# A hybrid encoder layer on eight cores: group 1's normalisation of v moved, and the last group's final scaling read from PSUM

## The chip, the cores and the metric

The kernel runs on all 8 cores of one Trainium2 chip. Each core does the same work on its own share of the batch, with no exchange between cores. The metric is the device time in microseconds of the slowest core.

The names used below: PE is TensorE (matrix multiplies), DVE is VectorE, ACT is ScalarE, POOL is GpSimd, SP is SyncE, which here only starts DMA transfers. Every engine works through its own queue strictly in order and waits at semaphores for the others.

## The reference

One layer over `x` (32 prompt sequences of 2048 positions, 1024 wide, and 16 short sample sequences of 16 positions), cut to what matters:

```
mod = silu(c) @ w_ada + b_ada ; shift, scale, gate = split(mod)
h   = rmsnorm(x, norm_g) * (1 + scale) + shift
z   = h @ w_in                       # u | v | ga | q | f | i | gb, 512 columns each
v   = layernorm(v, ln_v_g, ln_v_b)
sp  = (masked w_sp, 128 x 128 per channel group) applied to v over positions, + b_sp
a   = u * sp * silu(ga)
q, k, log f from q and f ; o, S = chunked linear recurrence of 4 heads (state 128 x 128)
b   = rmsnorm(o, gnorm_g) * silu(gb)
x   = x + gate * (concat(a, b) @ w_out)
y   = rmsnorm(x, g_final) * (1 + scale_f) + shift_f     # the final norm
```

Outputs are y of prompt and sample, the final states of both, and the normalised v rows of the sample.

## The kernel before

A core has 4 prompt sequences and 2 sample sequences. The prompt positions are worked in 16 groups of 512 positions (group g belongs to sequence g // 4); the two samples form group 16, `NP`, padded to 64 rows. Iteration `it` (functions `pe_iter`, `act_iter`, `dve_iter`, `pool_iter`) takes three groups at once: g = it is projected (v, f, q, gb, ga, u, i in this order), p = it - 1 goes through attention, state, output projection and residual, q = it - 2 through the final norm and out. The tail (`pe_tail` and its fellows) does this for p = 15, q = 14 and the samples. All orders are written out by hand, one program per engine; there is no planner.

**PSUM** has 8 banks of 128 x 512 fp32. `take` hands them out in turn, skips those that are held (`keep=True`, until `let_go`), and makes PE wait until the last reader of the bank's former content is done. So a bank's next use depends on how many are held.

**The v path of a group.** PE writes the four tiles of v into four banks (`pe_v`). DVE takes their statistics (`dve_bn`, L1260 and L1261), POOL makes the reciprocal deviation (`pool_rsv`, LNV at L1590, RSV at L1594), DVE the negative mean times it (`dve_nb`, L1269), and ACT writes the normalised tiles to VH (`act_vh`, L896). That last step frees the four banks. For group 1, `pool_rsv` stands in POOL's queue in iteration 0, between heads 1 and 2 of `pool_kq` (KI at L1659, QD at L1661). After the four v tiles and one f tile of group 1, PE does 16 products of 6 rows for the modulation (`pe_modf`, units 0 to 3), whose second bank is that of v tile 0 of group 1, and then f tile 1 and the transposes of KI (`pe_tk`).

**Per head h of group 0**: ACT `act_ln` (L935), DVE `dve_scan` (L1384), ACT `act_e` (two exponentials, L950 and L951, and DEC), POOL `pool_kq`. In iteration 0 the scans and exponentials of heads 2 and 3 come last.

**The tail on DVE** (`dve_tail`): masks and state of group 15; scans of the sample; then `dve_fin` (L1287, the final scaling, for q = 14 in tiles X and p = 15 in tiles Win, here called XL), `dve_smp_u` (L1493), four `dve_rn` (L1395 and L1396, MIXB), `dve_smp_sp` (L1501), residuals `dve_xr` (L1416) of the eight output halves, and the sample's steps. `dve_fin` multiplies a 128 x 1024 tile in SBUF by a column RSTD and by the row GF, also in SBUF. POOL adds the row SHF to each tile (`pool_y`, L1612); the last tile alone is added on DVE (`dve_yl`, L1488). SP stores each tile (`sp_y`). PE's tile `i` of the sample takes the bank of the sample's `u`, which `dve_smp_u` frees; when `i` is done, SP loads the last two residual tiles XL 2 and 3 (L1897) over the weights of that section.

Of the kernel before, what the change touches and what calls it, by code (L numbers as in the profile page):

```python
# [7 lines left out]
AF = mybir.ActivationFunctionType  # L8
# [3 lines left out]
NSEQ = 4  # L12
# [46 lines left out]
def build():  # L59
# [213 lines left out]
    s_out, s_outs, s_xg, s_xr, s_ss2 = sig("s_out", 8), sig("s_outs", 0, 2), sig("s_xg", 0, 4), sig("s_xr", 8), sig("s_ss2", 4, 1)  # L273
    s_ln2, s_rst2, s_fin, s_y = sig("s_ln2", 1, 1, 4), sig("s_rst2", 1, 1, 4), sig("s_fin", 4, 1), sig("s_y", 4, 1, 3)
    s_yd = sig("s_yd")
# [449 lines left out]
    def pe_tail(pe):  # L725
# [26 lines left out]
        pe_smp_sp(pe)  # L752
        pe_out_b(pe, p, (2, 3))
        pe_out_done(p)
        pe_smp_att(pe)
# [239 lines left out]
    def act_iter(act, it):  # L995
# [6 lines left out]
        act_f(act, g, 0)  # L1002
        act_vh(act, g)
        for h in (1, 2, 3):
# [55 lines left out]
        act_kk(act, g, 3)  # L1060
        act_e(act, g, 2)
        act_e(act, g, 3)

# [37 lines left out]
    def act_smp_so(act):  # L1101

        for n in range(2):
# [3 lines left out]
            i.then_inc(s_so.sem, 1)  # L1107

    def act_tail(act):
        g, p, q = NP, NP - 1, NP - 2  # L1110
# [27 lines left out]
        act_ib(act, g, 0)  # L1138
        act_so(act)
        act_sq2(act, p, 0)  # L1140
        act_rst2(act, p, 0)
# [139 lines left out]
    def dve_fin(dve, q, t):  # L1281
        if not live(q) or t >= GR[q].NT:
            return
        TS = GR[q].TS
        if t == 0:
            dve.wait_ge(d_gf.sem, 16 * NSEQ + 32 if GR[q].smp else 16 * (q // 4 + 1))
        nc.vector.scalar_tensor_tensor(xr(q, t), xr(q, t), rst2v(q)[:TS, t:t + 1], GFS if GR[q].smp else two(GF[:]), ALU.mult, ALU.mult)._wait_ge(  # L1287
            s_rst2.sem, s_rst2.at(q, t) if q == NP - 1 else s_rst2.done(q)).then_inc(s_fin.sem, 1)
# [129 lines left out]
    def dve_iter(dve, it):  # L1418
        g, p, q = it, it - 1, it - 2
        s0_ = 0 if it == 1 else -1  # L1420
        for t in range(4):
            if t == 2:
                dve_fin(dve, q, 0)
            dve_bn(dve, g, t)
        dve_nb(dve, g)
        dve_modr(dve, it, 0)
# [49 lines left out]
        dve_h(dve, g + 1, 3)  # L1476
        dve_tp(dve, it)
        dve_scan(dve, g, 2)
        for i in range(4):
            dve_xr(dve, p, i)  # L1480
# [3 lines left out]

    def dve_yl(dve):

        q, t = NP - 1, 3
        nc.vector.tensor_tensor(xr(q, t), xr(q, t), two(SHF[:]), ALU.add)._wait_ge(s_fin.sem, s_fin.at(q, t)).then_inc(s_yd.sem, 1)  # L1488
# [33 lines left out]
    def dve_tail(dve):  # L1522
        g, p, q = NP, NP - 1, NP - 2
        for h in range(4):
            dve_att(dve, p, h)
        for n in range(4):
            dve_st(dve, p, n)
        dve_bn(dve, g, 0)
        dve_fin(dve, q, 0)
        dve_nb(dve, g)  # L1530
        for h in range(4):
            dve_scan(dve, g, h)
        dve_fin(dve, q, 1)
        dve_smp_u(dve)
        dve_rn(dve, p, 0)
        dve_rn(dve, p, 1)
        dve_fin(dve, q, 2)
        dve_rn(dve, p, 2)
        dve_rn(dve, p, 3)
        dve_fin(dve, q, 3)  # L1540
        dve_smp_sp(dve)
        dve_xr(dve, p, 0)
        dve_xr(dve, p, 1)
        dve_smp_att(dve)
        dve_xr(dve, p, 2)
        dve_xr(dve, p, 3)
        dve_xr(dve, p, 4)
        dve_fin(dve, p, 0)
        dve_smp_og(dve)
        dve_xr(dve, p, 5)  # L1550
        dve_fin(dve, p, 1)
        dve_smp_rn(dve)
        dve_xr(dve, p, 6)
        dve_fin(dve, p, 2)
        dve_xr(dve, p, 7)
        dve_st(dve, g, 0)
        dve_st(dve, g, 1)
        dve_xr(dve, g, 0)
        dve_xr(dve, g, 1)
        dve_fin(dve, p, 3)  # L1560
        dve_yl(dve)
        dve_fin(dve, g, 0)
        dve.wait_ge(d_shf.sem, 16 * NSEQ + 32)
        nc.vector.tensor_tensor(xr(g, 0), xr(g, 0), SHFS, ALU.add)._wait_ge(s_fin.sem, s_fin.at(g, 0)).then_inc(s_yd.sem, 1)
# [210 lines left out]
    def pool_tail(pool):  # L1775
# [9 lines left out]
        pool_y(pool, q, 0)  # L1785
        pool_y(pool, q, 1)
        pool_sbf(pool, g, 0)
        pool_sbf(pool, g, 1)
        pool_vf(pool)
        pool_smp_kq(pool)  # L1790
        pool_smp_mixa(pool)
        pool_y(pool, q, 2)
        pool_y(pool, q, 3)
        for t in range(3):
            pool_y(pool, p, t)

# [108 lines left out]
    def sp_y(sp, q, t):  # L1905
        if not live(q):
            return
        if GR[q].smp:
            sp.wait_ge(s_yd.sem, 2)
            sp.dma_start(out=ys[0:16, :], in_=XS[0:16, :]).then_inc(d_smo.sem, 16)  # L1910
            sp.dma_start(out=ys[16:32, :], in_=XS[32:48, :]).then_inc(d_smo.sem, 16)
            return
        if q == NP - 1:
            sp.wait_ge(s_yd.sem if t == 3 else s_y.sem, 1 if t == 3 else s_y.at(q, t))
            sp.dma_start(out=yp[q * 512 + t * 128:q * 512 + (t + 1) * 128, :].rearrange("p (j c) -> p j c", j=2), in_=XL[t]).then_inc(d_xl[t].sem, 16)
            return
# [40 lines left out]
    def sp_program(sp):  # L1957
# [95 lines left out]
        sp_x(sp, NP - 1, (2, 3))  # L2053
        sp_y(sp, NP - 2, 1)
        sp.wait_ge(s_vf.sem, 3)
        sp.dma_start(out=vso[0:16, :], in_=VHF[0:16, :]).then_inc(d_smo.sem, 16)
        sp.dma_start(out=vso[16:32, :], in_=VHF[32:48, :]).then_inc(d_smo.sem, 16)
        sp_kt(sp, NP)
        sp.wait_ge(s_so.sem, NSEQ)
        sp.dma_start(out=spo[NSEQ - 1].rearrange("h d v -> d h v"), in_=ST[0][:]).then_inc(d_spo.sem, 16)  # L2060
# [90 lines left out]
```

## Time and profile before

| | |
|---|---|
| time, median of 3 runs | 1228.8 us (1206.66 to 1228.99) |
| profiled execution | 1205.61 us |
| its spans, first to last instruction, 8 cores | 1199.4 to 1203.5 us |
| PE busy | 1152.7 us, 96% |
| DVE busy | 860.2 us, 72% |
| ACT busy | 749.3 us, 62% |
| POOL busy | 624.1 us, 52% |
| DMA | 181.27 MB moved, mean 151 GB/s |

The span is of one core; the profiled execution's own time is some 2 us above the longest of them. Busy shares say how much an engine worked over the whole run; where the time is lost must be read from the waits of the engine that is nearly always busy, PE, and at the two ends of the run, where it is not. The detailed rows are of core 1, whose span is 1203.5 us.

### The profile page before, as it was taken

To read this page: it belongs to the slowest core of one execution; us is meant where nothing else is said; L and a number is where in the kernel's file an instruction comes from. 1 tells how busy PE (TensorE), PEld (TensorE's weight loads), DVE (VectorE), ACT (ScalarE), POOL (GpSimd) and SP (SyncE) were. 2 spreads that over 40 slices of the span, in tenths; PEclk is the share of its full clock that TensorE was granted. 3 is DMA by queue.
4 is the path that set the end of the run, shared out by engine and by line. 5 is a ranking of instruction groups with operands and counts; after the bars stand their busy time and mean duration, and the time that the engine had idled before them with its cause. 6 is when DMAs were issued, how large, how long until landed. Compare 5 with 4: busy or idle time off the path is not lost.

```text
span 1202.8 us, 20277 instructions; the slowest of 8 cores (1199.4 to 1203.5 us)
## 1 busy us (share of the span) xinstructions
PE 1152.7 (96%) x6391; PEld 557.7 (46%) x6391; DVE 860.2 (72%) x1225; ACT 749.3 (62%) x1279; POOL 624.1 (52%) x536
## 2 busy tenths in 40 slices
PE   6797999999999999999999999999999999999985
PEld 2343444544444454544444454544445454544442
DVE  2527587777767676777767686777767686775688
ACT  1257366575757776575757776575767776574773
POOL 3315326555556555655556545654556545655474
PEclk9899999999999999999999999999999999999988
DMA  9999638343436795344436785354436785351386
GB/s 205 178 206 193 157 109 176 126 120 123 123 107 204 198 221 122 119 112 138 123 99 207 202 213 130 106 120 144 123 95 206 209 215 127 103 123 61 92 194 199
DMA packets 166173, 181.27 MB, mean 151 GB/s; under 512 B 124972, under 2 KB 129068, under 8 KB 164920
## 3 DMA queue, kind: packets, MB, share of 16 engines
q1 hardware_dynamic: 161296, 157.92, 46.9%
q0 software_dynamic: 4752, 22.02, 10.5%
q8 instruction: 55, 0.90, 0.3%
q14 instruction: 46, 0.38, 0.1%
q10 hardware_dynamic: 24, 0.05, 0.0%
HBM read 135.34 MB, written 35.45 MB: 142 GB/s over the span
## 4 chain that ended last, share of the span: by engine, by line
PE 86%; DVE 7%; issue 3%; ACT 1%; POOL 1%; DMA 1%; DVEq 0%; ACTq 0%; POOLq 0%; SPq 0%
PE bank L352 86%; DVE Win L1287 1%; DVE XU L1238 1%; DVE MIXB L1396 1%; DVE X L1287 1%; DVE EE L1384 1%; DVE WOG L1279 0%; DVE ST L1335 0%; DMA KT<-KI 0%; ACT JUNK L845 0%; DVE KT L1395 0%; POOL KI L1659 0%; ACT JUNK L829 0%; DVE KI L1358 0%; DVE Win L1416 0%
## 5 line engine op out<-in xcount | busy, mean ns | idle before, releaser
L352 PE MATMUL bank<-HT,Win 128*128 128x512 bf16 (+1 forms) x2720 | 583.7, 368 | 0.7 <-DVE MIXB L1221 0.6
L352 PEld LDWEIGHTS bank<-HT,Win 128*128 128x128 bf16 x2720 | 249.8, 98 | 275.8 <-issue 4.0
L352 PE MATMUL bank<-Win,HT 128*128 128x512 bf16 (+1 forms) x1048 | 239.1, 381 | 4.9 <-DVE SG L1493 3.0
L1612 POOL TENSOR_TENSOR X<-X,SHF 128x1024 f32<-128x1024 f32 x60 | 167.1, 2795 | 83.4 <-DVE X L1287 83.4
L1647 POOL TENSOR_TENSOR MIXA<-SG,KI 128x512 bf16<-128x512 f32 x64 | 97.2, 1519 | 135.4 <-DVE KI L1358 135.4
L352 PEld LDWEIGHTS bank<-Win,HT 128*128 128x128 bf16 (+1 forms) x1048 | 100.8, 98 | 118.6 <-issue 8.1
L1238 DVE SCALAR_TENSOR_TENSOR XU<-XU,RSTD,GB 128x1024 f32<-128x1024 f32 (+1 forms) x63 | 122.8, 1951 | 34.9 <-POOL RSTD L1583 34.9
L1659 POOL TENSOR_TENSOR KI<-TH,EE 128x512 bf16<-128x512 f32 x64 | 83.2, 1299 | 84.1 <-ACT EE L951 79.6
L352 PE MATMUL bank<-WOG,MIXA 128*128 128x512 bf16 x512 | 124.6, 381 | 0.6 <-DVE Win L1416 0.6
L352 PE MATMUL bank<-WOG,MIXB 128*128 128x512 bf16 x512 | 123.7, 379 | 0.0
L1335 DVE SCALAR_TENSOR_TENSOR ST<-ST,DP,bank 128x128 f32<-128x128 f32 x240 | 67.6, 344 | 46.4 <-PE bank L352 35.7
L1661 POOL TENSOR_TENSOR QD<-Q,EE 128x512 bf16<-128x512 f32 x64 | 97.3, 1520 | 0.0
L1416 DVE TENSOR_TENSOR X<-bank,X 128x512 f32<-128x512 f32 x120 | 76.8, 679 | 25.9 <-PE bank L352 25.9
L1343 DVE TENSOR_TENSOR SG<-bank,SG 128x512 f32<-128x512 f32 x64 | 43.7, 683 | 69.4 <-PE bank L352 69.4
L1251 DVE TENSOR_TENSOR XU<-XU,SHB 128x1024 bf16<-128x1024 f32 (+1 forms) x63 | 90.7, 1442 | 2.4 <-ACT SHB L790 0.8
L1384 DVE TENSOR_TENSOR_SCAN EE<-EE,BM 128x520 f32<-128x520 f32 x64 | 85.1, 1331 | 1.7 <-ACT EE L935 1.7
L1631 POOL TENSOR_TENSOR SBF<-ST,DP 128x512 bf16<-128x512 f32 x60 | 62.5, 1041 | 45.9 <-DVE ST L1335 36.8
L874 ACT ACTIVATE SGB<-bank 128x512 bf16<-128x512 f32 x64 | 38.2, 597 | 74.8 <-PE bank L352 74.3
L1287 DVE SCALAR_TENSOR_TENSOR X<-X,RST,GF 128x1024 f32<-128x1024 f32 x60 | 78.8, 1332 | 1.4 <-POOL RST L1604 1.3
L854 ACT ACTIVATE TH<-bank 128x512 f32<-128x512 f32 x64 | 38.3, 605 | 66.7 <-PE bank L352 66.6
L352 PEld LDWEIGHTS bank<-WOG,MIXA 128*128 128x128 bf16 x512 | 49.9, 98 | 62.3 <-issue 3.7
L352 PEld LDWEIGHTS bank<-WOG,MIXB 128*128 128x128 bf16 x512 | 50.0, 98 | 60.3
(209 smaller groups left out, 1512.0 us busy)
## 6 DMA issues: line engine op xcount, KB each, us to landing
X<-xp SPq DMA_DIRECT2D x60, 512.0 KB, 6.5
yp<-X SPq DMA_DIRECT2D x60, 512.0 KB, 3.7
XU<-xp SPq DMA_DIRECT2D x59, 512.0 KB, 5.8
Win<-w_in POOLq DMA_DIRECT2D x7, 1024.0 KB, 24.8
SG<-w_outt SPq DMA_DIRECT2D x12, 512.0 KB, 5.5
X<-w_out SPq DMA_DIRECT2D x8, 512.0 KB, 8.6
RB<-w_outt SPq DMA_DIRECT2D x6, 512.0 KB, 5.3
EE<-w_outt SPq DMA_DIRECT2D x6, 512.0 KB, 4.3
```

Of the source, the lines that this page charges most:

```text
L352: return nc.tensor.matmul(out, lhsT, rhs, start=start, stop=True, skip_group_check=True)
L1238: nc.vector.scalar_tensor_tensor(v, v, RSTD[:TS, t:t + 1], two(GB[:TS, :]), ALU.mult, ALU.mult)._wait_ge(s_rstd.sem, s_rstd.at(g, t // 2 i ...
L1251: nc.vector.tensor_tensor(two(hx(t)[:TS]), xu(g, t)[:TS], two(SHB[:TS, :]), ALU.add)._wait_ge(s_xm.sem, s_xm.at(g, t)).then_inc(s_h.sem, 1)
L1287: nc.vector.scalar_tensor_tensor(xr(q, t), xr(q, t), rst2v(q)[:TS, t:t + 1], GFS if GR[q].smp else two(GF[:]), ALU.mult, ALU.mult)._wait_g ...
L1335: i = nc.vector.scalar_tensor_tensor(ST[n % 2][:, h, :], S[:, h, :], dec[:, h:h + 1], b[:, h, :], ALU.mult, ALU.add)
L1384: nc.vector.tensor_tensor_scan(ev(1, g, h), ev(0, g, h), BM[:, :], 0.0, ALU.add, ALU.mult)._wait_ge(s_ln.sem, s_ln.at(g, h)).then_inc(s_e. ...
L1416: nc.vector.tensor_tensor(xh, b[:TS, 0:512], xh, ALU.add)._wait_ge(s_out.sem, s_out.at(p, i)).then_inc(s_xr.sem, 1)
L1612: nc.gpsimd.tensor_tensor(xr(q, t), xr(q, t), SHFS if GR[q].smp else two(SHF[:]), ALU.add)._wait_ge(s_fin.sem, s_fin.at(q, t)).then_inc(s_ ...
L1631: nc.gpsimd.tensor_tensor(SBF[:, n, :, :], S[:], dec.unsqueeze(2).broadcast_to([128, 4, 128]), ALU.mult).then_inc(s_sbf.sem, 1)
L1647: nc.gpsimd.tensor_tensor(MIXA[:, g % 2, cg, 0:T], SG[:, cg, 0:T], SPb[:, cg % 2, GR[g].so:GR[g].so + T], ALU.mult)._wait_ge(s_spb.sem, s_ ...
L1659: nc.gpsimd.tensor_tensor(by_half(kiv(g)[:, h, 0:T]), by_half(TH[:, h, 0:T]), halves(g, h, 1), ALU.mult)._wait_ge(s_ei.sem, s_ei.at(g, h)) ...
L1661: nc.gpsimd.tensor_tensor(by_half(qdv(g)[:, h, 0:T]), by_half(Q[:, h, 0:T]), halves(g, h, 0), ALU.mult).then_inc(s_qd.sem, 1)
```

## The change

Two places. **At the start**: the DVE steps `dve_bn` and `dve_nb` of group 1 leave the head of iteration 1 and are put around the scan of head 2 at the end of iteration 0; ACT's `act_vh` of group 1 leaves iteration 1 and stands between the exponentials of heads 2 and 3 of group 0. **In the tail**: PE takes two banks and holds them to the end; ACT copies the scaling row GF of the last sequence into them in halves (`act_gfp`, two activations, after `act_so`); `dve_fin` of group 15 works in two halves of 512 columns that read the row from PSUM; `dve_smp_u` and all four `dve_rn` come ahead of `dve_fin(14, 1)`, and `dve_fin(14, 3)` goes behind the residuals of two tiles; the SHF adds of group 15 all go to DVE (`dve_yl(t)`), and POOL's three are dropped; POOL's add of tile 1 of group 14 goes behind `pool_smp_kq`, and SP's store of it behind `sp_kt(NP)`.

```diff
@@ pe_tail
         pe_smp_sp(pe)
         pe_out_b(pe, p, (2, 3))
+        for hf in range(2):
+            take(pe, ("gf", hf), s_fin, s_fin.done(p), keep=True)
         pe_out_done(p)
@@ act_iter
         act_f(act, g, 0)
-        act_vh(act, g)
+        if it != 1:
+            act_vh(act, g)
...
         act_e(act, g, 2)
+        if it == 0:
+            act_vh(act, 1)
         act_e(act, g, 3)
@@ new, called in act_tail behind act_so
+    def act_gfp(act):
+        act.wait_ge(s_ib.sem, s_ib.done(NP))
+        act.wait_ge(s_rn.sem, s_rn.done(NP - 1))
+        act.wait_ge(d_gf.sem, 16 * NSEQ)
+        for hf in range(2):
+            nc.scalar.activation(bank_of["gf", hf][:, 0:512], GF[:, hf * 512:hf * 512 + 512], AF.Copy).then_inc(s_shb.sem, 1)
@@ dve_fin
+        if q == NP - 1:
+            dve.wait_ge(s_shb.sem, 3)
+            dve.wait_ge(s_rst2.sem, s_rst2.at(q, t))
+            for hf in range(2):
+                i = nc.vector.scalar_tensor_tensor(xr(q, t)[:, hf, :], xr(q, t)[:, hf, :], RSTD[:, t:t + 1], bank_of["gf", hf][:, 0:512], ALU.mult, ALU.mult)
+            i.then_inc(s_fin.sem, 1)
+            return
@@ dve_iter
-            dve_bn(dve, g, t)
-        dve_nb(dve, g)
+            if it != 1:
+                dve_bn(dve, g, t)
+        if it != 1:
+            dve_nb(dve, g)
...
         dve_tp(dve, it)
+        if it == 0:
+            dve_bn(dve, 1, 0)
+            dve_bn(dve, 1, 1)
         dve_scan(dve, g, 2)
+        if it == 0:
+            dve_bn(dve, 1, 2)
+            dve_bn(dve, 1, 3)
+            dve_nb(dve, 1)
...
         dve_scan(dve, g, 3)
@@ dve_tail
-        dve_fin(dve, q, 1)
         dve_smp_u(dve)
-        dve_rn(dve, p, 0)
-        dve_rn(dve, p, 1)
+        for h in range(4):
+            dve_rn(dve, p, h)
+        dve_fin(dve, q, 1)
         dve_fin(dve, q, 2)
-        dve_rn(dve, p, 2)
-        dve_rn(dve, p, 3)
-        dve_fin(dve, q, 3)
         dve_smp_sp(dve)
         dve_xr(dve, p, 0)
         dve_xr(dve, p, 1)
         dve_smp_att(dve)
         dve_xr(dve, p, 2)
         dve_xr(dve, p, 3)
+        dve_fin(dve, q, 3)
         dve_xr(dve, p, 4)
         dve_fin(dve, p, 0)
+        dve_yl(dve, 0)
         dve_smp_og(dve)
         dve_xr(dve, p, 5)
+        dve_smp_rn(dve)
         dve_fin(dve, p, 1)
-        dve_smp_rn(dve)
+        dve_yl(dve, 1)
...
+        dve_yl(dve, 2)
         dve_fin(dve, p, 3)
-        dve_yl(dve)
+        dve_yl(dve, 3)
@@ pool_tail
         pool_y(pool, q, 0)
-        pool_y(pool, q, 1)
         pool_sbf(pool, g, 0)
         pool_sbf(pool, g, 1)
         pool_vf(pool)
         pool_smp_kq(pool)
+        pool_y(pool, q, 1)
         pool_smp_mixa(pool)
         pool_y(pool, q, 2)
         pool_y(pool, q, 3)
-        for t in range(3):
-            pool_y(pool, p, t)
@@ sp_program
-        sp_y(sp, NP - 2, 1)
         sp.wait_ge(s_vf.sem, 3)
...
         sp_kt(sp, NP)
+        sp_y(sp, NP - 2, 1)
```

## Rows read from the trace of the kernel before

**Rows 1.** The page: busy us, share of the span, instructions.

```profile
PE 1152.7 (96%) x6391; PEld 557.7 (46%) x6391; DVE 860.2 (72%) x1225; ACT 749.3 (62%) x1279; POOL 624.1 (52%) x536
```

**Rows 2.** Waits of PE, whole run: us in total, times, longest.

```profile
PE bank L352 <- ACT VH L896: 6.4, 1, 6.4
...
PE bank L352 <- DVE SG L1493: 3.0, 1, 3.0
```

**Rows 3.** Timeline of PE: start, us, what, count [idle before, releaser].

```profile
107.17 5.34 PE L352 MATMUL bank<-Win,HT 128*128 128x512 bf16 x24
112.35 1.89 PE L352 MATMUL bank<-HT,Win 128*128 128x512 bf16 x8
120.67 6.40 PE L352 MATMUL bank<-WOG,SC 128*6 128x512 bf16 x16 [6.43 <-ACT VH L896]
```

**Rows 4.** Windows: busy PE, PEld, DVE, ACT, POOL; granted clock; DMA.

```profile
120.60:127.00 6.40, 6.33 (x16) 1.87 (x16) 0.00 (x0) 2.71 (x5) 4.06 (x6) 0.55 0.99 331
```

**Rows 5.** Timeline of all engines from 107 to 120 us.

```profile
107.15 1.29 DVE L1203 CAST HT<-bank 128x512 bf16<-128x512 f32 x2 [1.06 <-PE bank L352]
110.11 3.56 DVE L1384 TENSOR_TENSOR_SCAN EE<-EE,BM 128x520 f32<-128x520 f32 x2 [1.67 <-ACT EE L935]
114.32 0.64 ACT L951 ACTIVATE EE<-EE 128x520 f32<-128x520 f32 x1
116.00 0.67 DVE L1260 BATCH_NORM_STATS2 STATS<-bank 128x6 f32<-128x512 f32 x1
116.70 0.18 DVE L1261 BATCH_NORM_AGGREGATE MV<-STATS 128x2 f32<-128x6 f32 x1
117.25 1.03 POOL L1594 TENSOR_TENSOR RSV<-LNV,NHALF 128x4 f32<-128x4 f32 x1
118.27 1.17 POOL L1659 TENSOR_TENSOR KI<-TH,EE 128x512 bf16<-128x512 f32 x1
118.31 1.14 DVE L1269 SCALAR_TENSOR_TENSOR NB<-MV,RSV 128x4 f32<-128x4 f32 x1 [1.43 <-POOL RSV L1594]
119.49 2.79 ACT L896 ACTIVATE VH<-bank,NB,RSV 128x512 bf16<-128x512 f32 x4 [0.94 <-DVE NB L1269]
```

**Rows 6.** Timeline of PE in the tail.

```profile
1163.98 3.57 PE L352 MATMUL bank<-Win,HT 128*64 128x512 bf16 x8 [2.97 <-DVE SG L1493]
...
1176.72 1.02 PE L352 MATMUL bank<-WOG,MIXA 128*128 128x512 bf16 x4 [1.30 <-DVE Win L1416]
```

**Rows 7.** Timeline of DVE in the tail.

```profile
1159.75 3.76 DVE L1287 SCALAR_TENSOR_TENSOR X<-X,RST,GF 128x1024 f32<-128x1024 f32 x1
...
1173.93 1.28 DVE L1287 SCALAR_TENSOR_TENSOR X<-X,RST,GF 128x1024 f32<-128x1024 f32 x1
...
1175.90 1.28 DVE L1416 TENSOR_TENSOR Win<-bank,Win 128x512 f32<-128x512 f32 x2
...
1180.17 0.69 DVE L1416 TENSOR_TENSOR Win<-bank,Win 128x512 f32<-128x512 f32 x1 [1.48 <-DMA Win<-xp]
...
1183.35 2.66 DVE L1287 SCALAR_TENSOR_TENSOR Win<-Win,RSTD,GF 128x1024 f32<-128x1024 f32 x1
...
1185.94 0.41 DVE L1519 TENSOR_TENSOR EE<-EE 128x256 f32<-128x256 f32 x1
1186.39 2.45 DVE L1520 TENSOR_TENSOR HT<-EE,SGB 128x256 bf16<-128x256 f32 x1
...
1196.47 1.23 DVE L1488 TENSOR_TENSOR Win<-Win,SHF 128x1024 f32<-128x1024 f32 x1
...
1198.92 1.22 DVE L1564 TENSOR_TENSOR XU<-XU,Win 64x1024 f32<-64x1024 f32 x1
```

**Rows 8.** Timeline of POOL in the tail.

```profile
1160.04 2.37 POOL L1612 TENSOR_TENSOR X<-X,SHF 128x1024 f32<-128x1024 f32 x1
```

**Rows 9.** Timeline of ACT, the price of a copy of 128x512.

```profile
1132.48 0.61 ACT L911 ACTIVATE IB<-bank 128x512 bf16<-128x512 f32 x1
```

**Rows 10.** Chain that ended last, in order of time: start, us, what.

```profile
1167.69 12.39 DMA Win<-xp
```

More of the change, by code:

```diff
@@ L273, in build @@
     s_out, s_outs, s_xg, s_xr, s_ss2 = sig("s_out", 8), sig("s_outs", 0, 2), sig("s_xg", 0, 4), sig("s_xr", 8), sig("s_ss2", 4, 1)
-    s_ln2, s_rst2, s_fin, s_y = sig("s_ln2", 1, 1, 4), sig("s_rst2", 1, 1, 4), sig("s_fin", 4, 1), sig("s_y", 4, 1, 3)
+    s_ln2, s_rst2, s_fin, s_y = sig("s_ln2", 1, 1, 4), sig("s_rst2", 1, 1, 4), sig("s_fin", 4, 1), sig("s_y", 4, 0, 0)
     s_yd = sig("s_yd")
@@ L1139, in act_tail @@
         act_so(act)
+        act_gfp(act)
         act_sq2(act, p, 0)
@@ L1483, in dve_iter, with dve_yl @@
             dve_xr(dve, p, i)
-    def dve_yl(dve):
-        q, t = NP - 1, 3
+    def dve_yl(dve, t):
+        q = NP - 1
+        if t == 0:
+            dve.wait_ge(d_shf.sem, 16 * NSEQ)
         nc.vector.tensor_tensor(xr(q, t), xr(q, t), two(SHF[:]), ALU.add)._wait_ge(s_fin.sem, s_fin.at(q, t)).then_inc(s_yd.sem, 1)
@@ L1532, in dve_tail @@
             dve_scan(dve, g, h)
+        dve_smp_u(dve)
+        for h in range(4):
+            dve_rn(dve, p, h)
         dve_fin(dve, q, 1)
-        dve_smp_u(dve)
-        dve_rn(dve, p, 0)
-        dve_rn(dve, p, 1)
         dve_fin(dve, q, 2)
-        dve_rn(dve, p, 2)
-        dve_rn(dve, p, 3)
-        dve_fin(dve, q, 3)
         dve_smp_sp(dve)
@@ L1908, in sp_y @@
         if GR[q].smp:
-            sp.wait_ge(s_yd.sem, 2)
+            sp.wait_ge(s_yd.sem, 5)
             sp.dma_start(out=ys[0:16, :], in_=XS[0:16, :]).then_inc(d_smo.sem, 16)
@@ L1913, in sp_y @@
         if q == NP - 1:
-            sp.wait_ge(s_yd.sem if t == 3 else s_y.sem, 1 if t == 3 else s_y.at(q, t))
+            sp.wait_ge(s_yd.sem, t + 1)
             sp.dma_start(out=yp[q * 512 + t * 128:q * 512 + (t + 1) * 128, :].rearrange("p (j c) -> p j c", j=2), in_=XL[t]).then_inc(d_xl[t].sem, 16)
```

## The prediction

> **What bounds the kernel now.** I read the page first: PE is busy for 96% of the span and DVE for 72% [rows 1]. So a step on DVE, ACT or POOL matters only where PE or the last store waits for it, and the next view is the list of PE's waits. Apart from the prologue it has two entries of size [rows 2]: 6.4 us once for ACT's VH, and 3.0 us once for DVE's SG at L1493. They are the two places that the change touches. PE's timeline shows where the first lies: after f tile 1.0 it stands 6.43 us, and then its 16 small products take 6.40 us [rows 3]. At full clock a product of 512 columns takes 0.222 us (24 in 5.34), so 16 take 3.55; the window over them shows a granted clock of 0.55, that is the lower level, 1.2 GHz, for most of it [rows 4]. The standstill thus costs 6.4 us and about 2.9 more in the slow stretch behind it. The second wait has the same shape: 2.97 us of standstill, then 8 products in 3.57 us [rows 6], where 8 at full clock take 1.89 [rows 3], 1.7 lost. Last I read DVE's timeline to the end of the run: from 1180.17, when the residual tile XL 2 has landed, to the last add, which ends at 1200.14, DVE is the engine without gaps [rows 7], while PE is done before that. So the end is set by DVE's queue.
>
> **The start.** What moves: four pairs of statistics, NB, and four activations VH; nothing is added. The new order on DVE, step by step. The casts end at 108.44 [rows 5]. Tiles v0 and v1 are in their banks (the run of v1 to v3 ends at 112.51 [rows 3], a tile each 1.73 us), so two pairs, each 0.80 us from start to start, end at 110.04. Scan 2 starts at 110.11 as before. The two scans took 3.56 together [rows 5], so one is 1.8, and ends near 111.9. Two more pairs, the last behind v3 at 112.51, end near 113.5. Before, the fourth pair ended at 116.88 [rows 5]. So MV comes 3.4 us earlier (2.8 if the first scan took 2.4 of the 3.56). Behind it the chain is unchanged: RSV from 117.25, NB 118.31 to 119.45, VH at 119.49 [rows 5]. NB takes 1.14 because POOL runs KI beside it; KI of head 2 needs the exponential that ends at 114.96 [rows 5], before RSV ends near 114.9, so I leave NB at that length. ACT is free from about 115.2, VH starts near 116.1, and PE goes on at 120.67 - 3.4 = 117.3. **3.4 us** gained, standstill 3.0.
>
> What becomes of the slow stretch the trace does not show for a standstill of that length at this place. Its loss is bounded by 0 and by today's 2.9 us; the nearest row is the 2.97 us standstill, which lost 1.7 [rows 6]. I take 1.7, a gain of **1.2 us** (0 to 2.9).
>
> What is queued behind the moved waits: scan 3 behind NB on DVE (to about 118), and the exponentials of head 3 behind VH on ACT, so at 119.0 to 120.3 instead of at 115.1. POOL's KI of head 3 then runs at 120.5 to 121.7. Before, it stood behind RSV and head 2 and came at 120.5 as well, since KI of head 2 started at 118.27 and each of POOL's steps takes 1.17 [rows 5]. PE's transposes need it at 117.3 + 3.5 + 1.9 = 122.7 at the earliest, so about a microsecond of cover is left. Beyond this PE is the engine that runs through to the tail, so the start is worth **4.6 us** (2.8 to 6.3).
>
> **The tail, up to the residuals.** `dve_smp_u` goes ahead of a scaling that takes 3.76 us [rows 7] where the same form takes 1.28, because POOL's add runs from 1160.04 to 1162.41 beside it [rows 8]. PE's tile i can then follow at 1161.0 instead of 1163.98, and its slow 1.7 us may go too: up to 4.6 us for PE. But PE's gain meets DVE. Ahead of the first residual stand four pairs of `dve_rn`, two scalings and the sample's step. Between 1159.75 and 1175.90 [rows 7] that was the work; one scaling of 1.28 leaves it, and some of the stretching by POOL goes, of which the first scaling had 2.5 and I count 1.7 saved net. The first residual comes near 1173, 2.9 earlier. Then the price of the held banks: counted through `take`, output tile 4 sat in the bank of output 0, so it waited for the first residual (1175.90, PE at 1176.72 [rows 6]); with two banks held it gets the bank of output 3, so it waits for the fourth, four residuals and a mask later, 2.9 us. PE restarts near 1176.0, 0.7 earlier, after a standstill of over 5 us, and the slow clock may take 1.7 of that. Output 4 is then ready between 1177.8 and 1179.5. The other condition of the fifth residual is the load of XL 2, issued at 1167.69 when i is done, 12.39 us long [rows 10]; it is issued near 1163 now and lands near 1175.5, so it no longer decides. The fifth residual moves from 1180.17 to 1179.6 (1177.9 without a slow clock): **0.6 us**.
>
> **The tail, to the end.** DVE from there: three more SHF adds of 1.23 [rows 7] are +3.7 us. Two copies of 0.61 [rows 9] on ACT lie in its idle time. The halves: two PSUM operations of 512 columns took 1.28 in a row and the whole scaling of 1024 took 1.28 [rows 7], so +0. POOL's three adds are gone, so what they stretched goes back: a scaling of 2.66 against 1.28 and the sample's product of 2.45 against 0.41 [rows 7], -3.4 us. Net +0.3. One scaling of group 14 (1.28) came in ahead of the fifth residual, in DVE's idle time. I take the tail as 0.3 us faster, and with DVE's neighbours counted roughly between 4.6 slower (the rival below) and 2.5 faster.
>
> Against the halves speaks the Trainium skill, "VectorE: DVE Perf Modes", section "The TRN2 errata — SBUF-src ops pay a fixed extra latency per instruction": its table has 58 cycles for an SBUF operation and 120 for one from PSUM, at 0.96 GHz. By it four scalings in two halves would be 0.8 us slower, an estimate from that page; the trace does not agree with it in [rows 7], where the lengths are equal. For them speaks "SBUF — State Buffer", section "Who interferes with whom": an operation with one SBUF input does not meet GpSimd, one with two does, and who issues first blocks the other. With that rule the 1.28 us and 3.76 us of one form [rows 7, 8] agree.
>
> **Sum.** 4.6 + 0.3 = 4.9 us against the profiled execution's own time, 1205.61: **1200.7 us**. The same program's three runs have a median of 1228.8, 23.2 us above that execution, and the lowest is 1206.66; the sum names a difference, and measured against the median it would give 1223.9.
>
> **Rivals.**
> - *The DVE queue turns against the tail* (slower). The adds and `dve_rn` have two SBUF inputs and now stand beside POOL's casts, sample steps and adds of group 14. The place is the stretch from 1160 to the first residual; if each of the six pairs and scalings ends 1 us behind its length, the first residual is back at 1176.3, output 4 starts at 1180.1, at the low clock ends at 1183.6, and with 1.2 for `dve_yl(0)` behind POOL's last add the end is 4.6 us later. It decides from the point where the first residual is later than today's 1175.90. With the same blocking on scan 2 the start gives its lower bound 2.8, and the slow stretch moves over to the transposes and eats another 1.9: 1205.6 + 4.6 - 0.9 = 1209.3. For it: the 3.76 and 2.66 rows. Against it: three POOL adds less. Chance 0.08.
> - *Only the start counts*: the tail comes out 1 to 3 us slower by the bank of output 4 alone. 1201.0 + 2 = 1203. Chance 0.22.
> - *The start is given back*: exponentials of head 3 behind VH make KI late and PE waits at the transposes for what it gained. Then only the tail is left: 1205.3. Chance 0.10.
> - *Both places gain fully*: no slow stretch at either, 6.3 + 2.5: 1196.8. Chance 0.20.
> - *My forecast*, 1199 to 1202.5: chance 0.40.
>
> **How the numbers follow.** A difference of 2% is what a measurement of this kernel can tell from no change. All cases lie within 2% of the execution before; the largest gain is 0.7%. Same 0.94, faster 0.04, slower 0.02, the rest for what no row shows. By the cases the range is 1196 to 1206. The runs before stand up to 23.4 us above the execution summed on, and the time of the changed kernel can stand there in the same way, so the range reaches to 1225; the forecast's own range is 1199 to 1202.5.
>
> **What would show it.** In the changed kernel PE's wait for VH should be 3.0 us instead of 6.4, with VH starting near 116.1, and the 16 small products should take 3.5 to 5.2 us. KI of head 3 should not be a releaser of PE. The wait for SG should be gone, and in its place PE should wait some 5 us for the fourth residual ahead of output 4. DVE's halves should take 0.69 each with no stretching, the four SHF adds 1.23 each, and DVE should be without gaps from about 1175 of the shifted time to the end. The forecast is wrong if scan 2 ends later than 113, if a DMA releases the fifth residual, or if the stretch from the fifth residual to the last add is not within 1 us of today's 20.

## The result, and the profile after

The changed kernel took **1203.0 us** (median of 11 runs, 1201.8 to 1227.2). The kernel before, on the same chip, had a median of 1228.8, but in part of the executions of either kernel the cores of one die (four of the eight), or of both, run 20 to 200 us longer at a lower granted clock; with those left out (the others are called comparable below) the ratio is **0.9975**, with a 95% interval of 0.9964 to 0.9986. That is 3.0 us less, between 1.7 and 4.3, and the two medians are no measure of the change. The profiled executions say the same: 1205.61 us before, 1202.41 after.

PE's waits of the changed kernel, whole run, slowest core (us in total, times, longest), answer to [rows 2]:

```profile
PE bank L352 <- DVE Win L1437: 3.9, 1, 3.9
PE bank L352 <- ACT VH L898: 3.7, 1, 3.7
```

The wait for VH is 3.7 us where it was 6.4. The wait for SG is gone. In its place stands a wait for a residual add (Win, L1437), the fourth one, 3.9 us long.

The start in the timeline, all engines (start, us, what, [idle before, releaser]; "..." stands for rows left out), to hold against [rows 3, 5]:

```profile
108.44 2.43 DVE L1405 TENSOR_TENSOR_SCAN EE<-EE,BM 128x520 f32<-128x520 f32 x1
...
112.30 0.18 DVE L1275 BATCH_NORM_AGGREGATE MV<-STATS 128x2 f32<-128x6 f32 x1
...
113.91 1.14 DVE L1283 SCALAR_TENSOR_TENSOR NB<-MV,RSV 128x4 f32<-128x4 f32 x1 [1.44 <-POOL RSV L1627]
115.09 2.79 ACT L898 ACTIVATE VH<-bank,NB,RSV 128x512 bf16<-128x512 f32 x4 [1.56 <-DVE NB L1283]
116.27 6.57 PE L352 MATMUL bank<-WOG,SC 128*6 128x512 bf16 x16 [3.69 <-ACT VH L898]
...
119.21 1.18 POOL L1692 TENSOR_TENSOR KI<-TH,EE 128x512 bf16<-128x512 f32 x1 [3.04 <-ACT EE L953]
```

The chain runs as described: scan 2, the last aggregate, RSV, NB, VH, PE. But scan 2 is 2.43 us long, and the 16 small products behind the shorter standstill still take 6.57 us on this core. The windows over them and over PE's slow products in the tail (busy PE, PEld, DVE, ACT, POOL; granted clock; DMA) answer to [rows 4]: 0.53 and 0.56 granted, so 1.2 GHz for most of both:

```profile
116.20:122.70 6.50, 6.43 (x16) 1.89 (x16) 1.06 (x1) 5.96 (x10) 3.41 (x5) 0.53 1.02 356
...
1173.00:1178.00 5.00, 5.00 (x24) 2.32 (x23) 2.99 (x3) 1.40 (x5) 3.42 (x2) 0.56 1.21 230
```

The tail on DVE, timeline, with one of POOL's adds, answers to [rows 7]:

```profile
1166.40 2.48 DVE L1308 SCALAR_TENSOR_TENSOR X<-X,RST,GF 128x1024 f32<-128x1024 f32 x2
...
1169.56 1.28 DVE L1437 TENSOR_TENSOR Win<-bank,Win 128x512 f32<-128x512 f32 x2
...
1171.73 2.34 POOL L1645 TENSOR_TENSOR X<-X,SHF 128x1024 f32<-128x1024 f32 x1
1172.28 2.88 DVE L1308 SCALAR_TENSOR_TENSOR X<-X,RST,GF 128x1024 f32<-128x1024 f32 x1
1177.17 0.69 DVE L1437 TENSOR_TENSOR Win<-bank,Win 128x512 f32<-128x512 f32 x1 [2.01 <-DMA Win<-xp]
1177.77 1.40 DVE L1303 SCALAR_TENSOR_TENSOR Win<-Win,RSTD,bank 128x512 f32<-128x512 f32 x2
1179.20 1.23 DVE L1520 TENSOR_TENSOR Win<-Win,SHF 128x1024 f32<-128x1024 f32 x1
...
1181.73 0.42 DVE L1552 TENSOR_TENSOR HT<-EE,SGB 128x256 bf16<-128x256 f32 x1
...
1196.18 1.22 DVE L1597 TENSOR_TENSOR XU<-XU,Win 64x1024 f32<-64x1024 f32 x1
```

The two scalings of group 14 ahead of the residuals now take 2.48 together, against 3.76 for one of them in [rows 7]. The sample's product (L1552) takes 0.42 against 2.45. The third scaling of group 14 (1172.28), which the change moved to between the fourth and the fifth residual, takes 2.88 where the form takes 1.28: it starts inside POOL's add and ends 1.09 us behind it. Yet the fifth residual still waits for the load of XL 2, and longer (2.01 against 1.48). The chain of waits gives the load's length, to hold against [rows 10], and PE's timeline shows the new standstill and the slow products behind it (4 in 1.89, where [rows 6] have 4 in 1.02):

```profile
1159.68 17.39 DMA Win<-xp
```

```profile
1172.50 1.02 PE L352 MATMUL bank<-WOG,MIXA 128*128 128x512 bf16 x4 [3.88 <-DVE Win L1437]
...
1176.19 1.89 PE L352 MATMUL bank<-WOG,MIXA 128*128 128x512 bf16 x4
```

One core is too few for a 3 us question, so I took the same marks from the timelines of all eight cores of each kernel. Below, "before" and "after" name the two kernels. The table has core medians in us; "start" runs from the casts ahead of scan 2 to PE's transposes of KI, "middle" from there to the start of the last residual of group 14 (on tiles X), and the last four columns count from that residual. "First" and "fifth residual" are the starts of those adds of group 15 (tiles Win). The "product with ONESM" is PE's sum of squares for the norm of the sample (`pe_smp_ms`), which stands in PE's queue behind output tiles 4 and 5. The "last add" is the end of DVE's add of the shift to the sample (L1564, in after L1597).

| kernel | standstill before the 16 products | the 16 products | start | middle | first residual | fifth residual | product with ONESM on PE | last add |
|---|---|---|---|---|---|---|---|---|
| before | 6.42 | 5.50 (4.92 to 6.51) | 20.68 | 1018.66 | 28.92 | 32.94 | 34.32 | 53.15 |
| after | 3.70 | 5.27 (4.92 to 6.57) | 17.73 | 1018.64 | 26.11 | 32.89 | 35.21 | 53.73 |

The start is **2.95 us** shorter and the tail **0.6 us longer**: 2.4 us together for the median core, 2.7 between the slowest cores' spans (1203.5 and 1200.8), 3.0 in the ratio.

### The profile page after: what moved, and what is told of

It reads as the page before. It is cut to its first block, busy times and chain, and to the rows that moved or that the text cites. A ratio compares the mean times of both kernels' runs of the same rounds, so it can differ in the third digit from the quotient of the medians.

```text
span 1200.8 us, 20295 instructions; the slowest of 8 cores (1197.5 to 1200.8 us)
## 1 busy us (share of the span) xinstructions
PE 1152.7 (96%) x6391; PEld 557.2 (46%) x6391; DVE 858.7 (72%) x1232; ACT 750.9 (63%) x1281; POOL 616.7 (51%) x533
## 4 chain that ended last, share of the span: by engine, by line
PE 88%; DVE 4%; issue 2%; DMA 2%; POOL 1%; ACT 1%; DVEq 0%; ACTq 0%; POOLq 0%; SPq 0%
PE bank L352 88%; DMA Win<-xp 1%; DMA KT<-KI 0%; DVE ST L1356 0%; DVE XU L1252 0%; DVE Win L1303 0%; DVE EE L1405 0%; POOL KI L1692 0%; ACT JUNK L831 0%; DVE KI L1379 0%; POOL MIXA L1680 0%; DVE XU L1265 0%; POOL QD L1694 0%; DMA PAR<-par 0%; DVE WOG L1293 0%
## 5 line engine op out<-in xcount | busy, mean ns | idle before, releaser
L1437 DVE TENSOR_TENSOR X<-bank,X 128x512 f32<-128x512 f32 x120 | 76.8, 679 | 25.9 <-PE bank L352 25.9
```

What stands on the lines that cost most here:

```text
L1437: nc.vector.tensor_tensor(xh, b[:TS, 0:512], xh, ALU.add)._wait_ge(s_out.sem, s_out.at(p, i)).then_inc(s_xr.sem, 1)
```

## The experiments

### Which part gives the gain: start alone, twice, and tail alone

`e1_start` and `e12_start_again` are one program, the kernel before with the change's edits of `act_iter` and `dve_iter` and nothing of the tail. `e2_tail` is the changed kernel with those edits undone.

> The kernel before with only the move of group 1's statistics, NB and VH. Theory (the whole gain is made at the start, since in the changed kernel the distance from the casts to f tile 1.1 fell from 18.9 to 16.0 us as the median of 8 cores and the tail did not get shorter): 2.5 to 3.3 us faster than the kernel before, ratio near 0.9976. PE's wait for VH 3.7 us. Rival (the gain is made in the tail, the start is given back): within 0.5 us of the kernel before, and e2_tail has the 3 us.

> The kernel of e1_start once more, since e1 gave no interval. In e1 the stretch from the casts to the transposes was 3.0 us shorter than before (17.6 against 20.7, medians of 8 cores) and the tail unchanged on the cores that ran undisturbed. Theory (the start is the whole of the gain): ratio 0.9975, 2.4 to 3.6 us faster than the kernel before. Rival (start and tail each carry a part): ratio 0.9982 to 0.9990.

> The changed kernel with only the tail part; group 1's normalisation stands where it stood before. Theory: the fifth residual still waits for the load of XL 2, which lands no earlier although it starts 4 us earlier, so the time is within 0.7 us of the kernel before (0.9994 to 1.0006), and PE waits 6.4 us for VH. Rival (the tail carries the gain): 2 to 3 us faster.

Tail alone: ratio 1.0002, 0.9992 to 1.0013, so **nothing** that can be told: the interval goes from 1.0 us faster to 1.6 us slower. Its first residual comes at 25.97 like after's, its fifth at 32.45, its last add at 53.09. Start alone had one comparable run in each of its two sets, 1203.72 and 1202.79, beside 1205.58 and 1205.26 as medians of before, and so no interval. The traces speak more clearly: standstill 3.70 in both, start 17.63 and 17.49, and the median span of a core over all comparable runs and dies is 1198.7 and 1199.1, against 1201.1 before and 1199.1 after. The gain is the start's; the traces support that well; in measured times it rests on the tail alone giving nothing, and on two single runs, 1.9 and 2.5 us under before.

### What decides the fifth residual: XL 2 loaded earlier, or the queues emptied

`e3_xl2` puts tile 2 of XL in a section that is free earlier, and issues its load with those of tiles 0 and 1:

```
-    XL = [sect((OGB, OI)[t // 2])[:, 1024 * (t % 2):...
+    XL = [sect((OGB, OGB, OGA, OI)[t])[:, 1024 * (t > 0):...
...
+                w = (s_gb, s_gb, s_ga, s_i)[t]
+                sp.wait_ge(w.sem, w.done(NP))
...
+        sp_x(sp, NP - 1, (2,))
...
-        sp_x(sp, NP - 1, (2, 3))
+        sp_x(sp, NP - 1, (3,))
```

`e5_small_wos` cuts the two transfers of the sample's output weights, which POOL issues at that time, from 1024 KB to 16 KB each; the sample's output projection is then not the reference's.

```
-        pool.dma_start(out=Win[:, hf, :, :]..., in_=w_outs[hf])...
+        pool.dma_start(out=Win[:, hf, 0, 0:64], in_=w_outs[hf][:, 0:64])...
```

> The changed kernel, but residual tile XL 2 goes over the upper half of the weights of ga, and is loaded as soon as the sample's ga is done, some 8 us earlier, ahead of the two loads of w_outs. Theory (the load decides the fifth residual): DVE waits for no DMA, the fifth residual follows the scaling of tile 3 of group 14 at once, 1.5 to 2 us earlier on the cores that waited, and the time is 1 to 2 us below the changed kernel. Rival (output tile 4, late by the bank and by the slow clock, decides): less than 0.4 us below the changed kernel, with PE as the releaser of the fifth residual.

> The changed kernel with the two loads of w_outs cut to 64 of 4096 columns, so the sample's output projection is not computed as in the reference. Theory (XL 2 shares the queues with w_outs, which are issued 4 us ahead of it): the load of XL 2 takes 5 to 9 us instead of 17.4 and the fifth residual waits for no DMA. Rival (the stores and transposes that SP starts behind it slow it): it still takes over 12 us.

Both take the DMA away as releaser of the fifth residual, on all eight cores; after has it on six. In its place PE releases the fifth residual on six cores of each, as the rival of `e3_xl2` had it. What the queues do, DMA issues from 1155 to 1182 us (KB each, median us to landing), first after and then `e5_small_wos`:

```profile
Win<-w_outs POOLq DMA_DIRECT2D x2, 1024.0 KB, 16.6
yp<-X SPq DMA_DIRECT2D x4, 512.0 KB, 9.6
Win<-xp SPq DMA_DIRECT2D x2, 512.0 KB, 17.8
```

```profile
yp<-X SPq DMA_DIRECT2D x4, 512.0 KB, 2.9
Win<-xp SPq DMA_DIRECT2D x2, 512.0 KB, 7.6
Win<-w_outs POOLq DMA_DIRECT2D x2, 16.0 KB, 6.7
```

The same load takes 17.8 us beside the weights and 7.6 without them. It is the bytes in the queues with it, and not the time of its issue, that set where it lands.

But the end follows only on some cores. `e3_xl2` has its fifth residual at 31.80, a microsecond earlier than after, and its last adds at 51.97 to 53.90 (median 52.81, 0.9 earlier than after; the latest core is 0.6 earlier). In the cores that end late PE's product with ONESM comes late (35.7 to 36.4 against 33.4 to 35.3). Its one comparable run was 1202.08, and no ratio can be given. `e5_small_wos` took 1205.6 in its one run against 1206.9 for before there, with a fifth residual at 32.44 and a last add at 53.76. So its last add did not move at all, and its product with ONESM came at 36.2, a microsecond later than in after. Behind the load stands a **second bound**, through PE.

### What the held banks cost and save: no PSUM copies, and output 4 in a free bank

`e4_nopsum` keeps the new order and takes out the copies, the two held banks and the halves: each scaling is one instruction with GF in SBUF.

```
-        for hf in range(2):
-            take(pe, ("gf", hf), s_fin, s_fin.done(p), keep=True)
...
-        act_gfp(act)
...
-            for hf in range(2):
-                i = nc.vector.scalar_tensor_tensor(xr(q, t)[:, hf, :], ..., bank_of["gf", hf][:, 0:512], ...)
+            i = nc.vector.scalar_tensor_tensor(xr(q, t), xr(q, t), RSTD[:, t:t + 1], two(GF[:]), ALU.mult, ALU.mult)
```

`e8_bank` keeps the banks, and moves the rotation on by one, so that output tile 4 takes a bank that is free by then:

```
         pe_smp_att(pe)
+        turn[0] += 1
         pe_out(pe, p, 4, "ab")
```

> The changed kernel, but the last group's scalings read the row from SBUF in one piece; no copy into PSUM, no held banks. Theory (POOL has nothing left to do beside them, so nothing is there to stretch them): each of the four scalings takes 1.27 us against 1.40 for two halves, PE's wait ahead of output tile 4 falls from 3.9 to about 1 us, and the end is 0.3 to 0.8 us earlier than in the changed kernel. Rival (the PSUM copy is what keeps them short): at least one of them takes over 1.7 us and the time is 0.5 us or more above the changed kernel.

> The changed kernel, with one bank skipped ahead of output tile 4, so that this tile takes the bank that the sample's spatial step frees (DVE L1533) and not the one that the fourth residual frees. Theory (the two held banks cost a standstill of 3.9 us and a slow stretch behind it, which on some cores reaches DVE): PE waits about 1.1 us there, the granted clock stays at the upper level, the distance from the fifth residual to the end is 20.2 us on all cores instead of 20.2 on some and 21.3 to 22.0 on others, the longest tail of the 8 cores falls by 1 to 1.7 us, and the time by about 1 us. The fifth residual still waits for XL 2. Rival (DVE's own queue sets all of that stretch): tails as in the changed kernel, median 53.7 us from the last residual of group 14.

`e4_nopsum`: ratio 0.9981, 0.9968 to 0.9993, its interval largely that of the change. So neither expectation came whole: one scaling does take over 1.7 us, as the rival had it, but the time is not told apart from the change's. Two of its lines show what was exchanged, DVE and PE in the tail (core 7):

```profile
1177.11 2.58 DVE L1300 SCALAR_TENSOR_TENSOR Win<-Win,RSTD,GF 128x1024 f32<-128x1024 f32 x1
...
1182.59 1.28 DVE L1300 SCALAR_TENSOR_TENSOR Win<-Win,RSTD,GF 128x1024 f32<-128x1024 f32 x1
```

```profile
1171.40 1.02 PE L352 MATMUL bank<-WOG,MIXA 128*128 128x512 bf16 x4 [1.76 <-DVE Win L1434]
```

With the banks free PE stands 1.76 us instead of 3.88, its products stay at 1.02 for four, and the product with ONESM comes at 31.42 instead of 35.21. But the first scaling meets POOL's last add, the line below, which ends at 1178.61; the scaling ends 1.08 later. All eight last adds lie at 52.95 to 53.39, whether the fifth residual came at 31.57 or at 33.64.

```profile
1176.26 2.35 POOL L1642 TENSOR_TENSOR X<-X,SHF 128x1024 f32<-128x1024 f32 x1 [1.17 <-DVE X L1305]
```

`e8_bank`: product with ONESM at 30.75, last add at 52.72 (52.04 to 53.66), and late only where the load is late; its two comparable runs, 1200.96 and 1201.47, beside 1205.83 for before give no ratio.

### Both bounds taken away

`e9_bank_xl2` is `e8_bank` with the edit of `e3_xl2`.

> e8 and the early load of XL 2 (over the upper half of ga's weights) together. Theory: with neither the load nor the slow clock in the way the fifth residual follows the scaling of tile 3 of group 14 (31.2 to 31.8 us after the last residual of group 14 on every core, before 31.3 to 34.3), the tail is 51.6 to 52.0 us on every core, and the time 1.5 to 2.5 us below the changed kernel. Rival (PE's later tiles decide): the tail stays at 52.6 or more.

Ratio 0.9961, 0.9945 to 0.9976, comparable runs 1200.5 to 1201.0. The fifth residual is at 31.47 and every core ends between 51.3 and 52.1, 1.7 us under after by the medians. On all eight the last add ends 20.57 us behind the start of the fifth residual. The theory (51.6 to 52.0 on every core) came but for the width.

### What the slow stretch at the start hangs on

`e6_fill` fills PE's standstill ahead of the 16 products with 17 full products whose results nobody reads. `e7_f_first` puts the 16 products behind tile 1 of the next f instead of behind tile 0, so that 8 more products of real work stand ahead of the standstill.

```
+                    if m == 0 and hf == 0:
+                        for k in range(17):
+                            mm(bank_of["modf", 0, 0][:, 0:512], Win[:, SEC.index(OF), k % 8, 0:128], HT[:, k % 8, 0:512], True)
```

```
-    UNITS_F = {("f", 0): (0, 1, 2, 3), ...
+    UNITS_F = {("f", 1): (0, 1, 2, 3), ...
```

> The changed kernel, with 17 products of 512 columns that nobody reads put into PE's standstill for VH, into the first of the two banks of the modulation. Theory (the slow stretch of the 16 small products comes from the standstill before it): the granted clock stays at the upper level, the 16 products take 3.5 us instead of 5.3 as the median of the cores, and the time is 1.5 to 2 us below the changed kernel. Rival (the small products are slow by themselves, 6 rows and new weights each): they stay at 5 to 6 us and the time is the same or up to 0.4 us longer.

> The changed kernel, with the 16 small products behind f tile 1.1 instead of ahead of it, so that this tile's 1.73 us of work lie in PE's standstill for VH. Theory: the standstill falls from 3.7 to 2.0 us and what follows it comes 1.7 us earlier; the time is 1.5 to 2 us below the changed kernel, a little more if the slow stretch gets shorter too. Rival (ACT, with VH and the exponentials of head 3 behind it, or POOL's KI of head 3 decides next): PE waits for KI or for TH at the transposes or at f tile 1.2, and less than 0.6 us is gained.

PE's timeline, first of `e6_fill`, then of `e7_f_first`:

```profile
111.81 5.56 PE L352 MATMUL bank<-HT,Win 128*128 128x512 bf16 x25
117.30 3.62 PE L352 MATMUL bank<-WOG,SC 128*6 128x512 bf16 x16
```

```profile
117.33 3.61 PE L352 MATMUL bank<-WOG,SC 128*6 128x512 bf16 x16 [1.93 <-ACT VH L898]
...
122.48 2.75 PE L352 MATMUL bank<-HT,Win 128*128 128x512 bf16 x12 [0.45 <-ACT TH L856]
```

The 16 products take 3.62 and 3.61 us on every one of the eight cores of both kernels, against 4.92 to 6.57 in after. The windows have the granted clock at 1.00, in both:

```profile
116.00:122.00 6.00, 6.00 (x29) 2.26 (x28) 3.38 (x4) 5.68 (x9) 2.96 (x4) 1.00 1.01 345
```

```profile
116.00:122.00 6.00, 4.67 (x32) 2.22 (x32) 3.32 (x4) 5.71 (x9) 2.95 (x4) 1.00 1.02 282
```

So the small products are not slow by themselves, as the rival of `e6_fill` had it. With no standstill or one of 1.93 us the granted clock stays at 2.4 GHz; with one of 3.70 it falls on all of after's cores (in `e8_bank` one core of eight escaped with 3.70, in `e12_start_again` two). Both give 0.9959 (0.9944 to 0.9973) of before. After was not timed beside them, so between it and them the traces judge: start 15.98 with the filling and 14.29 with the moved products, instead of 17.73 (3.44 less: 1.77 of standstill filled, 1.67 of clock). The move gives back some: the middle is 1019.39 on the cores of die 0, 0.7 longer, with PE's new waits for TH (0.45, the row above) and for IB. Its tail is longer as well, a last add at 54.5 where after has 53.7, with the product with ONESM at 36.97 instead of 35.21. So of the 3.44 us some 1.5 are lost further on, and the kernel with the better start is no faster than the filled one. On that chip die 1 had a middle 1.6 to 2.7 us longer in all three kernels run there, so I don't read it.

### The best version, and one step too far

`e10_all` is `e9_bank_xl2` with the edit of `e7_f_first`. `e11_all_fin3` is that with the last scaling of group 14 moved up to the other two:

```
         dve_fin(dve, q, 2)
+        dve_fin(dve, q, 3)
         dve_smp_sp(dve)
...
         dve_xr(dve, p, 3)
-        dve_fin(dve, q, 3)
```

> e9 with f tile 1.1 ahead of the 16 small products as well. Theory: the gains add up, 1.5 to 2.5 us of the tail and 2 to 3 us of the start (the 16 products at full clock, the standstill 1.9 us), so 4 to 5 us below the changed kernel and a ratio of 0.993 to 0.994 to the kernel before. Rival (what is gained at the start is given back in the middle, where the distance from the transposes to the last residual of group 14 was 0.7 us longer with this order): 2 to 3 us below the changed kernel.

> e10 with the scaling of tile 3 of group 14 ahead of the sample's spatial step, so it runs beside no add of POOL, and POOL's last adds end before the fifth residual. Theory (two-SBUF-input operations of DVE wait for POOL's): the scaling takes 1.3 us instead of 2.9, all that follows is 1.0 to 1.6 us earlier, and the time is about 1 us below e10. Rival (the first residual, 1.2 us later, makes the fifth later by the same): within 0.4 us of e10.

`e10_all`: **1197.11 us** (1197.03 to 1197.55), ratio **0.9931** (0.9918 to 0.9944), the fastest of all, 8.3 us under before where the change gave 3.0. Start 14.29, middle 1019.38, last add 52.15, and the cores differ by 0.2 us in the tail, where after's differ by 1.9. DVE's timeline, with POOL's last add beside it:

```profile
1168.46 2.88 DVE L1309 SCALAR_TENSOR_TENSOR X<-X,RST,GF 128x1024 f32<-128x1024 f32 x1
1171.27 0.68 DVE L1438 TENSOR_TENSOR Win<-bank,Win 128x512 f32<-128x512 f32 x1
1171.42 2.36 POOL L1646 TENSOR_TENSOR X<-X,SHF 128x1024 f32<-128x1024 f32 x1 [1.17 <-DVE X L1309]
1171.87 1.39 DVE L1304 SCALAR_TENSOR_TENSOR Win<-Win,RSTD,bank 128x512 f32<-128x512 f32 x2
```

The fifth residual (L1438) follows the scaling of group 14 with no idle time: no load and no PE. What is left there is that scaling's own length, 2.88 us, stretched by POOL's add as in after. The halves start 0.45 us into POOL's add and take 1.39, as they do without it. That is what the PSUM copies are good for, and `e4_nopsum` is the counter-proof with 2.58.

`e11_all_fin3` went back to 0.9961 (0.9948 to 0.9974), 1200.92 us, 3.8 us above `e10_all`. Theory (1 us faster) and rival (within 0.4 us) both missed; the rival had the way right, a later first residual, but with 1.2 us for a delay of 3.2. Its lines, DVE and PE's waits:

```profile
1162.96 5.75 DVE L1309 SCALAR_TENSOR_TENSOR X<-X,RST,GF 128x1024 f32<-128x1024 f32 x3
```

```profile
PE bank L352 <- DVE KI L1534: 4.4, 1, 4.4
```

Two scalings in a row took 2.48; the third has to sit out POOL's add of 3.3 us, the sample's step behind it comes late, PE stands 4.4 us on every core, and on five of the eight its products stay slow up to the one with ONESM (fifth residual to last add 22.0 us, on the other three 20.2).

## Why the prediction was wrong, step by step

**The base.** The forecast of 1200.7 was the profiled execution's 1205.61 less the sum of 4.9 us. The measured difference is 3.0 us; the time lies 2.3 above the forecast and 0.5 above the forecast's own range. Of the sum's two terms the start was 4.6 and measures 2.95, and the tail was 0.3 faster and measures 0.6 slower (last add 53.15 to 53.73). The direction was right. The rival "only the start counts" is the case that came, as the tail gave nothing, and its time of 1203 is the measured one, but by luck: it kept 4.6 us for the start and took 1 to 3 us off for the tail, and the two errors offset each other.

**Start, standstill: mis-sized by 0.7.** The term was 3.4 us, it measures 2.73. The prediction had 2.8 as its value should scan 2, the first of the two, take 2.4 of their 3.56 us, and took half instead; it takes 2.43. The rest of the chain came as worked out: RSV, 1.14 for NB, VH about 1.2 after it, and KI of head 3, at 119.21, no releaser of PE.

**Start, slow stretch: mis-sized by 1.0.** The term was 1.2 us, it measures 0.2 (5.50 to 5.27). Two faults. Today's loss was read from one core, 6.40 us, while the eight cores had 4.92 to 6.51 and a median of 5.50, so some 1.9 us were there to lose and not 2.9. And the row that the 1.7 came from, the 2.97 us standstill in the tail, says what is lost, not that a standstill of 3.7 loses less than one of 6.4: it doesn't, measurably. At 1.93 us and with none the gain is all there; nothing between 1.93 and 3.70 was run at this place.

**Tail, up to the fifth residual: failed.** First residual: forecast 2.9 earlier, measured 2.81. Output 4 behind the fourth residual, PE standing about 5: measured 3.9, with the slow clock behind it. "It is issued near 1163 now and lands near 1175.5, so it no longer decides" is the step that failed. Counted from the last residual of group 14, on the slowest core of each kernel (core 1 of before, core 3 of after), it was issued 4.1 us earlier (16.5 after it, not 20.6), but took 17.39 instead of 12.39 us, and landed 0.9 later. A DMA that releases the fifth residual was one of the prediction's own signs of being wrong, and it came. A duration from the row of before was carried to another time in the queues, where the sample's weights of 2 MB were still ahead. The fifth residual moved by 0.05 instead of 0.6. A smaller miss stands beside it: the scaling of group 14 that was put "in DVE's idle time" was counted at 1.28 us and takes 2.88 beside POOL's add. On all of after's cores the fifth residual comes later still, so it cost nothing there, but with the load and PE out of the way it is what the fifth residual follows (`e10_all`).

**Tail, what the end hangs on: failed.** The prediction read DVE's gapless stretch behind the load of XL 2 as the bound. Before's eight cores say otherwise: the fifth residual comes between 31.7 and 33.8, and the last add at 52.7 to 53.4 whatever it does. On core 0 of before, where XL 2 was early, the first scaling took up the slack, DVE and POOL in the timeline:

```profile
1176.08 4.66 POOL L1612 TENSOR_TENSOR X<-X,SHF 128x1024 f32<-128x1024 f32 x2
...
1178.59 3.23 DVE L1287 SCALAR_TENSOR_TENSOR Win<-Win,RSTD,GF 128x1024 f32<-128x1024 f32 x1
...
1185.71 2.45 DVE L1520 TENSOR_TENSOR HT<-EE,SGB 128x256 bf16<-128x256 f32 x1
```

POOL's adds end at 1180.74, and the scaling 1.08 later; on cores 1 and 6, where the load was late, the same scaling took only 1.72 and 1.61. On all eight cores it ends 1.08 to 1.19 us behind that add, DVE has next to no idle time from there to the end, and the last add comes 24.2 to 24.4 us behind the first residual. And behind it stand the 2.66 and 2.45 of [rows 7], each beside another of POOL's adds. So POOL's queue of adds was the bound before; this is read from the traces, and not shown by a run, as none took those adds alone away. The change removes it, and two others take its place; for after's eight cores the last add is, within 0.1 us, the later of (fifth residual + 20.24) and (product with ONESM + 17.55). Core 1 is of the first kind, 34.31 + 20.24 = 54.5; core 7 of the second, 36.36 + 17.55 = 53.9; on core 0 both give 52.7. The same two numbers, taken from after alone, give the last add of the six other kernels with this tail (`e2_tail`, `e3_xl2`, `e5_small_wos`, `e6_fill`, `e7_f_first`, `e11_all_fin3`) to within 0.15 us on 47 of their 48 cores. The one that is 0.3 off, in `e3_xl2`, has 20.57 behind its fifth residual as `e9_bank_xl2` and `e10_all` have: there the fifth residual comes so early that POOL's last add stretches the first SHF add of group 15, 1.57 us instead of 1.23. `e3_xl2` lowers one bound and `e8_bank` the other, each by itself 0.9 to 1.0 us of the median, and both together 1.7 us. The second bound is the price of the held banks that the prediction had counted, but charged to output 4 alone.

**Tail, the stretch to the end: the direction right, the halves mis-sized by 0.5.** Halves forecast at 1.28 for a pair, measured 1.40. The SHF adds took 1.23 and the stretching went (0.42 for 2.45). "Within 1 us of 20" held on six cores with 20.2; the two at 21.2 and 21.5 are those on which the product with ONESM decided. Against the cores of before whose fifth residual was latest, so that nothing hid it (19.52), the stretch is 0.7 longer: the 0.3 net of the forecast, and 4 pairs by 0.12 = 0.5 for the halves.

On those halves the Trainium skill, "VectorE: DVE Perf Modes", section "The TRN2 errata — SBUF-src ops pay a fixed extra latency per instruction", would have a scaling in two halves cost 0.19 us more than in one piece, an estimate from its 58 and 120 cycles. The prediction set that aside for equal lengths of another operation; 1.40 against 1.28 is 0.12 us for a pair, so the trace has the sign of that estimate and two thirds of its size. The Trainium skill, "SBUF — State Buffer", section "Who interferes with whom", has a VectorE instruction with two SBUF inputs blocked by a GpSimd one that reads SBUF, and one with a single SBUF input not. The trace agrees at each place: 2.58 and 3.23 for one piece, 1.39 for the halves, beside the same add.

**Rival "DVE queue turns against the tail"**: the first residual came 2.8 earlier, so its point was never reached. **Rival "start is given back"**: KI of head 3 released nobody, and the middle did not change (1018.66, 1018.64).

## What to carry to other kernels

Before a bound is read from the core that ended last, mark it on all cores: if the candidate varies by 2 us and the end does not, something else sets the end. Take out one bound of a tail alone and the next one hides part of the gain, here 0.7 to 0.8 of 1.7 us; look for the pair. A bank that is held pushes each later taker one place on in the rotation, and a transfer issued 4 us earlier into full queues landed no earlier here; count what is in the queues with it.

## What the runs showed of the hardware

TensorE's granted clock: with a standstill of 1.93 us ahead of them, or none, 16 products of 512 columns took 3.6 us on all 32 cores of the four kernels that have it so, and the windows over them in `e6_fill` and `e7_f_first` show 1.00 granted, which is 2.4 GHz; with 3.70 or 6.42 they took 4.92 to 6.57 on all 16 cores of after and before, with no clear difference between the two lengths (three cores of other kernels kept the clock with 3.70). Cutting 6.42 to 3.70 bought nothing of the clock that can be told from the spread; cutting it to 1.93 bought all of it.

A load of 512 KB took 7.6, 12.4 or 17.8 us by what else was in the queues. And a VectorE scaling with two SBUF inputs that meets one of POOL's adds ends some 1.1 us behind that add (1.08 on most cores), whenever it started: 2.58, 2.88 and 3.23 us for a form of 1.28. That also absorbs the jitter of the loads: before's tail varied by 0.7 us over the cores, after's by 1.9, and e10's, with no load and no PE in it, by 0.2.
